# One exponential per weight in the SSD scan of prompt groups, decay sums through DRAM, dt and decays inside the convolution, norms by log and exp

### What does this kernel compute?

```python
def rmsnorm(x, g):
    y = xf * lax.rsqrt(jnp.mean(xf * xf, axis=-1, keepdims=True) + RMS_EPS)
    return y * g
def ssd_scan(x, dt, A, Bm, Cm, h0):                # chunks of T = 128 tokens, 32 heads of 64, 8 groups of 4 heads
    cs = jnp.cumsum(dtc * A, axis=2)
    seg = cs[:, :, :, None] - cs[:, :, None]
    lmat = jnp.exp(jnp.where(causal, seg, -jnp.inf))
    cb = jnp.einsum('bclgn,bcsgn->bclsg', Cc, Bc)
    w = cb[..., None] * lmat * dtc[:, :, None]
    y_diag = jnp.einsum('bclsgr,bcsgrp->bclgrp', w, xc)
    states = jnp.einsum('bcsgn,bcsgr,bcsgrp->bcgrpn', Bc, jnp.exp(cs[:, :, -1:] - cs) * dtc, xc)
    # h <- h * exp(cs[-1]) + states, chunk by chunk; y = y_diag + C h exp(cs)
def ssd_mixer(...):
    dt = jax.nn.softplus(dt_raw + dt_bias)         # x, B, C: 4-tap causal conv, then SiLU
    y = (y + D_skip * xs) * jax.nn.silu(z)
    yg = yg * lax.rsqrt(jnp.mean(yg * yg, axis=-1, keepdims=True) + RMS_EPS)   # per group of 256
    return (yg * norm_w) @ w_out
```

### Which lines change?

The dt product moves ahead of the z and x products, and softplus, dt*A, the decay sums and their exponentials move into the first steps of the convolution. The decay sums of the blocks go as rows to DRAM and come back with heads and tokens along one partition per block. In the scan of prompt groups, two products per 4 heads (a mask of -1e30, then the selected row spread over the partitions) give the sums; 16 exponentials of 128 columns per step subtract the column's sum and add log dt through the bias, so one multiplication by C*B gives the weight, and x*dt, the spread of dt*A and the masking of C*B are gone. All weight multiplications are now on VectorE. The loops have 3 turns of lookback in place of 12, the y transposes are bf16, one VectorE operation writes them back, and y is stored in zs. Every norm takes rsqrt as exp(-0.5 log), on ScalarE alone, and table loads stand where the stages change. The samples' scan keeps its old form apart from the norm.

```diff
-        return ([((u, c), "w_in", 0, 8, c * 512, 512) for c in cols] + [((u, 12), "w_in", 0, 8, 6144, 32)]
+        dt = [((u, 12), "w_in", 0, 8, 6144, 32)]
...
-                e.activation(s[:, 1:2], s[:, 0:1], AF.Sqrt, bias=EPS, scale=1.0 / D).then_inc(*n_rt.inc((u, blocks[n])))
+                e.activation(s[:, 1:2], s[:, 0:1], AF.Ln, bias=EPS, scale=1.0 / D).then_inc(*n_rt.inc((u, blocks[n], "ln")))
+                e.wait_ge(*n_rt.at((u, blocks[n], "ln")))
+                e.activation(s[:, 2:3], s[:, 1:2], AF.Exp, scale=-0.5).then_inc(*n_rt.inc((u, blocks[n])))
...
+        for b in range(NB):
+            for kt in range(8):
+                m = e.matmul(PS[5][:, b * 32:(b + 1) * 32], hT[:, kt, b * 128:(b + 1) * 128], wv[:, kt, :], start=kt == 0, stop=kt == 7)
+        m.then_inc(*dt_mm.inc((u, NB - 1)))
...
+            if step == 5:
+                prep_pe(e, u)
...
+        e.activation(dts[:], dts[:], AF.Exp).then_inc(*dt_exp.inc(u))
+        e.wait_ge(*dt_exp.at(u))
+        e.activation(dts[:], dts[:], AF.Ln, bias=1.0).then_inc(*dt_ln.inc(u))
+        if gi >= G0 - 1:
+            e.wait_ge(*dt_ln.at(u))
+            e.activation(lndt[:], dts[:], AF.Ln, bias=1e-30).then_inc(*dt_ln.inc((u, "ln")))
+        e.preload_act_table_set(SILU)
...
+            if step == 6:
+                prep_act(e, u)
+        e.preload_act_table_set(LNEXP)
...
+                e.tensor_tensor(sa[:], dts[:], Abc[:].unsqueeze(1).to_broadcast([128, NB, 32]), ALU.mult).then_inc(*p_a.inc(u))
+            if step == 8:
+                prep_dve(e, u)
...
+                e.wait_ge(*p_cs.at(u))
+                e.dma_start(out=csd[0:nb].rearrange("b h l -> h b l"), in_=csT[:, 0:nb, :]).then_inc(*cs_st.dma(u))
...
+                e.wait_ge(*cs_st.at(u))
+                e.dma_start(out=csr[0:nb, :], in_=csd[0:nb].rearrange("b h l -> b (h l)")).then_inc(*cs_ld.dma(u))
...
+    def prep_pe(e, u):
+        e.wait_ge(*p_a.at(u))
+        if u[1] >= G0 - 1:
+            for i, b in enumerate(blocks_of(u)):
+                for w, lhs in enumerate((tri, ugt, ones)):
+                    e.matmul(PS[6][:, i * 96 + w * 32:i * 96 + (w + 1) * 32], lhs[:], sa[:, b, :], start=True, stop=True)
+            for i, b in enumerate(blocks_of(u)):
+                x = e.matmul(PS[7][0:32, i * 128:(i + 1) * 128], sa[:, b, :], tri[:], start=True, stop=True)
+            if u != US3:
...
+        e.preload_act_table_set(LNEXP)
+        e.wait_ge(*p_mm.at(u))
+        if u[1] < G0:
+            e.activation(sdec[:].rearrange("p b h -> p (b h)"), PS[6][:, 96:96 + (NB + 1) * 32], AF.Exp).then_inc(*p_act.inc((u, "state")))
+        if u[1] >= G0 - 1:
+            nb = len(blocks_of(u))
+            e.activation(dec3[:, 0:nb, :].rearrange("p b h -> p (b h)"), PS[6][:, 0:nb * 96], AF.Exp).then_inc(*p_act.inc(u))
+        e.preload_act_table_set(SILU)
...
+            e.tensor_copy(csT[:, 0:nb, :].rearrange("p b l -> p (b l)"), PS[7][0:32, 0:nb * 128]).then_inc(*p_cs.inc(u))
+            e.wait_ge(*dt_ln.at((u, "ln")))
+            e.tensor_tensor(vb[:, 0:nb, :], lndt[:, b0:b0 + nb, :], PS[6][:, 0:nb * 96].rearrange("p (b w) -> p b w", b=nb)[:, :, 0:32], ALU.subtract
+                            ).then_inc(*p_v.inc(u))
+            e.wait_ge(*p_act.at(u))
+            e.tensor_tensor(dte[:, 0:nb, :], dec3[:, 0:nb, 32:64], dts[:, b0:b0 + nb, :], ALU.mult).then_inc(*p_dte.inc(u))
...
+    def pscan_freed(u, name, k, i):
+
+        return {"tr": lambda: yp_out.at((u, k)), "yd": lambda: yd_ad.at((u, k, i)), "yo": lambda: yo_t.at((u, k, i)),
+                "st": lambda: st_ad.at((u, k, i)), "cb": lambda: w_dve.at((u, k, 3))}[name]()
...
+        for step in range(n + 4):
+            k = step
+            if k < n:
+                h0 = 16 * (k % 2)
+                for gg in range(4):
+                    if k:
+                        e.wait_ge(*d_e.at((u, k - 1, gg)))
+                    p = PS[gg][:, 0:512]
+                    e.matmul(p.rearrange("p (h l) -> p h l", h=4), ident_bf[:], negm[:].unsqueeze(1).to_broadcast([128, 4, 128]), start=True, stop=False)
+                    e.matmul(p, ident[0:nb, k // 2:k // 2 + 1].to_broadcast([nb, 128]), csr[0:nb, (h0 + 4 * gg) * 128:(h0 + 4 * gg + 4) * 128],
+                             start=False, stop=True).then_inc(*d_mm.inc((u, k, gg)))
+                p = PS[bank("cb", k, 0)]
+                if k == 0:
+                    e.wait_ge(*x_si.at((u, 31)))
+                    e.wait_ge(*x_bc.at((u, 23)))
+                for gg in range(4):
+                    g = 4 * (k % 2) + gg
+                    x = e.matmul(p[:, gg * 128:(gg + 1) * 128], BcT[:, g, cb_of(u, k)], CT[:, g, cb_of(u, k)], start=True, stop=True)
+                x.then_inc(*cb_mm.inc((u, k)))
...
+                e.wait_ge(*xD_d.at((u, k)))
+                for bk in range(2):
+                    p = PS[bank("yd", k, bk)]
+                    e.matmul(p[:, 0:512], ident_bf[:], xD[:, bk * 8:(bk + 1) * 8, :].rearrange("p h d -> p (h d)"), start=True, stop=False)
+                    for hh in range(8):
+                        h = h0 + bk * 8 + hh
+                        x = e.matmul(p[:, hh * 64:(hh + 1) * 64], WTs[k % 2][:, bk * 8 + hh, :], xs_tok[:, b, h * HD:(h + 1) * HD],
+                                     start=False, stop=hh == 7)
...
+        for step in range(n + 2):
+            k = step
+            if k < n:
+                for gg in range(4):
+                    e.wait_ge(*d_mm.at((u, k, gg)))
+                    if k:
+                        e.wait_ge(*w_dve.at((u, k - 1, gg)))
+                    for hl in range(4):
+                        h = 16 * (k % 2) + 4 * gg + hl
+                        x = e.activation(Es[gg][:, hl * 128:(hl + 1) * 128], PS[gg][:, hl * 128:(hl + 1) * 128], AF.Exp,
+                                         bias=vb[:, k // 2, h:h + 1])
+                    x.then_inc(*d_e.inc((u, k, gg)))
...
+                    e.copy(hst_bf[:, h0:h0 + 8, :], hst[:, h0:h0 + 8, :]).then_inc(*st_bf.inc((u, k, bk)))
...
+                r = sq[:, 8 + q0:12 + q0]
+                e.activation(r, sq[:, q0:q0 + 4], AF.Ln, bias=EPS).then_inc(*y_rt.inc((u, k, "ln")))
+                e.wait_ge(*y_rt.at((u, k, "ln")))
+                e.activation(r, r, AF.Exp, scale=-0.5).then_inc(*y_rt.inc((u, k)))
+                e.wait_ge(*y_rt.at((u, k)))
+                for gg in range(4):
+                    e.activation(zs[:, chunk_of(u, k), c0 + gg * 256:c0 + (gg + 1) * 256], yb[:, gg * 256:(gg + 1) * 256], AF.Identity,
+                                 scale=sq[:, 8 + q0 + gg:9 + q0 + gg]).then_inc(*y_n.inc((u, k, gg)))
...
+    def pscan_dve(e, u):
+        n = 2 * len(blocks_of(u))
+        for step in range(n + 4):
+            k = step
+            if k < n:
+                p = PS[pscan_bank(u, "cb", k, 0)]
+                for gg in range(4):
+                    e.wait_ge(*d_e.at((u, k, gg)))
+                    if gg == 0:
+                        e.wait_ge(*cb_mm.at((u, k)))
+                        if k >= 2:
+                            e.wait_ge(*yd_mm.at((u, k - 2, 1)))
+                    e.tensor_tensor(WTs[k % 2][:, 4 * gg:4 * gg + 4, :], Es[gg][:].rearrange("p (h l) -> p h l", h=4),
+                                    p[:, gg * 128:(gg + 1) * 128].unsqueeze(1).to_broadcast([128, 4, 128]), ALU.mult).then_inc(*w_dve.inc((u, k, gg)))
...
+                e.tensor_tensor(xw[:], xv, dte[:, k // 2, h0:h0 + 16].unsqueeze(2).to_broadcast([128, 16, HD]), ALU.mult).then_inc(*xw_d.inc((u, k)))
+            k = step - 3
+            if 0 <= k < n:
+                k0 = 8 * (k % 2)
...
+                e.wait_ge(*y_tr.at((u, k)))
+                e.tensor_tensor(hT[:, k0:k0 + 8, cb_of(u, k)], PSB[pscan_bank(u, "tr", k, 0)][:, 0:1024].rearrange("p (a q) -> p a q", a=8),
...
+                    e.tensor_tensor(hv, hv, dec3[:, i, 64 + h0 + bk * 8:64 + h0 + bk * 8 + 8].unsqueeze(2).to_broadcast([128, 8, HD]), ALU.mult
+                                    ).then_inc(*st_cd.inc((u, k, bk)))
+                xv = xs_tok[:, chunk_of(u, k), h0 * HD:(h0 + 16) * HD].rearrange("p (h d) -> p h d", h=16)
+                if k:
+                    e.wait_ge(*yd_mm.at((u, k - 1, 1)))
...
+                e.tensor_tensor(ybs[k % 2][:], ybs[k % 2][:], zs[:, chunk_of(u, k), c0:c0 + 1024], ALU.mult).then_inc(*y_z.inc((u, k)))
```

More of the change, by code:

```diff
@@ L110, in host_consts @@
     c["ones"] = np.ones((128, 128), np.float32)
+    c["neg"] = np.where(i[:, None] > i[None, :], -1e30, 0.0).astype(np.float32)
     x = np.arange(384) - 128
@@ L274, in build_program @@
     fms = [LS("fm", [128, T], BF16) for _ in range(3)]
+    norm_mark = LS.cur
     nS = ([LS("xn", [128, D], F32) for _ in range(3)], [LS("sqn", [128, D], BF16) for _ in range(2)])
-    LS2 = Arena(nc, ls_mark, 229000)
-    sc_p = scan_memory(LS2, 128, NB)
-    LS4 = Arena(nc, ls_mark + 4096, 229000)
+    LS4 = Arena(nc, LS.cur, 229000)
     sa = LS4("sa", [128, NB, 32], F32)
```

(158 more changed lines are left out.)

139 lines of the change are left out of this document (87 added, 52 removed).

### What does the profiler show before the change?

How to read it: one execution, slowest core, us unless ns; L and a number is a source line. 1 busy time by engine, 2 the same in 40 slices (tenths; PEclk the granted TensorE clock), 3 DMA queues, 4 the chain that set the end, 5 groups by cost and what they waited for, 6 DMA issues and landing times.

```text
span 5209.6 us, 71395 instructions; the slowest of 8 cores (5170.0 to 5209.6 us)
## 1 busy us (share of the span) xinstructions
PE 3678.3 (71%) x19960; PEld 1949.5 (37%) x19960; DVE 2983.1 (57%) x4520; ACT 2258.6 (43%) x5603; POOL 1808.9 (35%) x1309
## 2 busy tenths in 40 slices
PE   3877877968862588459797467887377885385665
PEld 2333434434331344334343433444333443342433
DVE  1755764674571275736466646558554748463374
ACT  2533633544441354445354444444453634552333
POOL 0331430431352043535044533135531225541162
PEclk9887887978985699779799678898788898696656
DMA  7792321321547433006332014132024231036595
GB/s 162 136 204 98 106 102 62 121 98 64 148 126 146 138 118 106 25 33 170 98 134 98 1 57 158 66 125 82 1 89 142 92 118 50 1 130 153 194 301 186
DMA packets 187875, 577.61 MB, mean 111 GB/s; under 512 B 36096, under 2 KB 115233, under 8 KB 132705
## 3 DMA queue, kind: packets, MB, share of 16 engines
q1 hardware_dynamic: 130450, 514.25, 29.3%
q0 software_dynamic: 57040, 58.79, 8.2%
HBM read 542.72 MB, written 93.13 MB: 122 GB/s over the span
## 4 chain that ended last, share of the span: by engine, by line
PE 39%; DVE 16%; issue 16%; ACT 11%; DMA 10%; POOL 6%; SPq 1%; DVEq 0%; ACTq 0%; POOLq 0%
PE psb L554 13%; PE psb L877 8%; PE psb L702 5%; DVE st L1101 4%; DVE ft L936 2%; PE psb L1002 2%; DMA ring<-w_up 2%; PE psb L1292 2%; DVE hT L517 2%; ACT PT L802 2%; DMA ring<-w_dn 2%; POOL xD L1559 1%; DMA ring<-wscr 1%; PE psb L490 1%; PE psb L1024 1%
## 5 line engine op out<-in xcount | busy, mean ns | idle before, releaser
L877 PE MATMUL psb<-hT,ring 128*128 128x512 bf16 (+1 forms) x4928 | 960.6, 359 | 57.2 <-DVE hT L517 20.8
L929 DVE SCALAR_TENSOR_TENSOR ft<-U,fcw,ft 128x512 f32<-128x512 f32 (+1 forms) x616 | 641.1, 1041 | 65.9 <-DVE ft L936 2.3
L877 PEld LDWEIGHTS psb<-hT,ring 128*128 128x128 bf16 x4928 | 449.5, 102 | 565.8 <-issue 73.5
L1101 DVE SCALAR_TENSOR_TENSOR st<-U,scw,st 128x512 f32<-128x512 f32 x696 | 552.1, 846 | 182.5 <-POOL st L1128 181.1
L954 POOL TENSOR_SCALAR ft<-U,fcw 128x512 f32<-128x512 f32 (+1 forms) x308 | 384.4, 1251 | 700.7 <-ACT U L913 694.4
L554 PE MATMUL psb<-ring,actb 128*128 128x512 bf16 (+1 forms) x2200 | 516.8, 400 | 85.3 <-ACT U L913 62.3
L1128 POOL TENSOR_SCALAR st<-U,scw 128x512 f32<-128x512 f32 x232 | 351.0, 1513 | 611.1 <-ACT U L1070 608.0
L507 ACT ACTIVATE sqn<-xg 128x1024 bf16<-128x1024 f32 (+1 forms) x117 | 123.3, 1054 | 938.6 <-DVE small L534 747.6
L566 DVE TENSOR_TENSOR xg<-xg,psb 128x512 f32<-128x512 f32 (+1 forms) x202 | 126.5, 681 | 663.5 <-PE psb L554 663.4
L947 POOL TENSOR_TENSOR actb<-actb,ft 128x512 bf16<-128x512 bf16 (+1 forms) x308 | 391.6, 1273 | 260.6 <-DVE ft L929 252.5
L936 DVE SCALAR_TENSOR_TENSOR ft<-U,fcw,ft 128x512 f32<-128x512 f32 (+1 forms) x616 | 430.9, 700 | 81.1 <-POOL ft L954 59.2
(11 more groups left out here) (274 smaller groups left out, 6209.9 us busy)
## 6 DMA issues: line engine op xcount, KB each, us to landing
ring<-wscr SPq DMA_DIRECT2D x341, 1024.0 KB, 4.8
wscr<-ring SPq DMA_DIRECT2D x53, 1024.0 KB, 9.5
ring<-w_up POOLq DMA_DIRECT2D x22, 1024.0 KB, 27.0
xg<-xp SPq DMA_DIRECT2D x32, 512.0 KB, 8.9
h0n<-sssm SPq DMA_DIRECT2D x16, 1024.0 KB, 10.6
o_sssm<-hnew SPq DMA_DIRECT2D x16, 1024.0 KB, 7.2
ring<-w_in POOLq DMA_DIRECT2D x12, 1024.0 KB, 21.8
ring<-w_dn POOLq DMA_DIRECT2D x10, 1024.0 KB, 22.1
```

Source lines behind the costliest of these rows:

```text
L877: x = e.matmul(PS[j % 4][:, 0:Tn], wv[:, kt, q * 128:(q + 1) * 128], hT[:, kt, 0:Tn], start=kt == 0, stop=kt == 7)
L929: e.scalar_tensor_tensor(t[:], u_tile(m, j)[:, 0:Tn], wj[:, 0:1], t[:], op0=ALU.mult, op1=ALU.add).then_inc(*u_t0.inc((u, j)))
L1101: e.scalar_tensor_tensor(t[:], U3[j % 5][:, k:k + T], wj[:, k:k + 1], t[:], op0=ALU.mult, op1=ALU.add).then_inc(*x_t[k].inc((u, j)))
```

### How fast was the old version?

| what | before |
|---|---|
| time, median of 3 runs (lowest, highest) | 5252.77 us (5215.62, 5425.56) |
| the profiled execution's own time; its span | 5211.15 us; 5209.6 us |
| PE, DVE, ACT, POOL busy, share of the span | 71%, 57%, 43%, 35% |
| chain that ended last, by engine | PE 39%, DVE 16%, issue 16%, ACT 11%, DMA 10%, POOL 6% |
| the four whole scans, end of the convolution to first projection | 197.5, 193, 194, 195 us |

### What happened to the run time?

The edit saved 6.6% of the run time.

The time fell from a median of 5264.19 us to 4900.83 us; the ratio is 0.9336, with a 95% interval of 0.9249 to 0.9423. The ratio goes by the fast runs alone and so is not the quotient of the two medians: of each kernel one run of four (5425.56 and 5161.42 us) was slow, and in such a run the cores of a die get a lower clock. The profiled executions, spans of 5209.6 and 4901.4 us, are 308 us apart, and it is these two that can be laid side by side.

The account below looks back on a forecast made before the run. A serial step of 13.5 us, with ScalarE's circle about 13 and VectorE's work 11 to 13, was to bound the scan. Gains of 280, 33, 20 and 35 less 24 made about 345 us, giving 4890 us, range 4790 to 5000.

Parts of the forecast that it names:

- start and drain: Ends of each whole scan: added to eight steps of 108 us, they were to give 125 to 130 us.
- The four whole scans: Prompt scans: about 70 us less in each of four, 280 us in all.
- 3 us more per group in the convolution: Convolution with VectorE full: early dt product, decays and table loads cost about 3 us in each of 8 groups, 24.
- a circle over ScalarE: New scan step: exponentials, weight product, state sums, state's copy and four normalizations form a chain of about 13 us.
- its way to lose: Scan: four PSUM banks, in-order queues and f32 products make steps about 27 us; time near 5310 us; slower chance 0.03.
- The step: New scan: 13.5 us per step, so 8 steps are 108 us.
- Softplus and decays under the convolution: Groups 0 to 2: softplus and decays leave the chain behind the convolution, saving 11 us each, 33 in all.
- Group 3: SSD stage of group 3: a gain of about 20 us.
- The norms: Some 22 norms lose a table load of 1.28 us and a reciprocal's handoff, saving about 35 us.

### Why was the prediction right, and where it was not?

The main cause of the measured outcome is the scan of the prompt groups. Its step was a closed chain of waits (a circle: each turn starts when the one before ends) over ScalarE and GpSimd, 21.2 us in the mean, and became one of 15.1 us. The four whole SSD stages lost 272 of the 308 us between the two profiled executions. Of the first scan's 69 us, eight shorter steps give 49, and start and drain, which fell from 28 to 8 us, the other 20. The shorter start and drain go with loops of 3 turns of lookback in place of 12, which no run tested alone.

- **The four whole scans, forecast 280 us less, against 3 us more per group in the convolution.** The scans lost 282 us: each took 126 to 129 us, where 125 to 130 had been forecast, after 198 to 200. The part of these stages ahead of the scan grew by 2.4 to 3.1 us each, which leaves the 272. The reading of the old scan as one circle with table loads and GpSimd's products in it held. The chain that ended last shows one turn of it, 22.69 us from one exponential to the next, with both table loads, x*dt, x*D and the state's decay on GpSimd in it:

```profile
2171.32 0.60 ACT E L1379
...
2178.45 1.28 ACT L1402
...
2180.74 1.29 ACT ybh L1406 x3
2182.04 1.28 ACT L1379
2183.34 0.61 ACT E L1379
...
2185.30 2.35 POOL xdt L1558
2187.64 2.84 POOL xD L1559
2190.48 2.01 POOL hst L1568 x2
...
2194.01 0.60 ACT E L1379
```

- **What was in the circle, by taking it out.** With the table loads and the reciprocal alone taken out of the kernel before, a stage lost 18.3 us; with x*dt alone left out, 10.1 us; with both, 28.3 us. The other 40 us of the 68 that a stage lost come from the new form as a whole (one exponential per weight, no spread of dt*A, no masking, no weight products on GpSimd, short loops), which was not split by runs; by the traces about half of them lie in the step and half in start and drain.
- **What sets the new step: the forecast named the wrong engine.** It took a circle over ScalarE, 13 us, as the bound, and named f32 products at the lower clock only in its way to lose, as part of a step of 27 us. The trace shows TensorE working 105.3 of 128.4 us at a granted clock of 0.55, with VectorE waiting 44.9 us for products queued behind the f32 ones that spread the decay sums. With those sums in bf16 the step fell to 10.1 us, and with the f32 products padded with zeros from 4 to 128 rows it fell to 10.0 us at a clock of 0.87. So the forecast circle is about 10 us, and TensorE set 15.1. With two table loads per step put back on ScalarE, the step stayed at 15.1 us.
- **Why the scan still came out right.** The step was forecast at 13.5 us and was 15.1, 13 us more over eight steps; start and drain were taken as 17 to 22 us and were 8. The two errors cancel, and that is luck.
- **Softplus and decays under the convolution, forecast 33 us in groups 0 to 2.** These stages lost 11.3, 9.1 and 9.9 us, 30 in all, with the 3 us per group that the forecast charged for the convolution already in it. Group 3, forecast at 20 before that charge, lost 7.7.
- **The norms, forecast 35 us: this term was mis-sized.** Attention, FFN and sample stages changed by 2 us together, in the wrong direction; in the mean of all eight cores they lost 9 us. With the new norms and table loads alone put into the kernel before, they lost 2 us. The forecast counted the load of 1.28 us that falls away once per norm and left out what comes instead: log and exp on ScalarE, two operations of 0.20 us per block, 0.29 us apart. With four blocks in a row on ScalarE most of the load is paid back: VectorE normalizes the first block 1.25 us earlier than before, counted from the first square (3.09 and 1.84 us), and the fourth 0.41 us earlier (7.63 and 7.22 us). From the norm's first square to the first product behind it took 12.96 us before (1976.11 to 1989.07) and 12.42 after (1935.43 to 1947.85).

The norm before, and the first block of the same norm after, on ScalarE's timeline:

```profile
1977.33 1.28 ACT L500 ACT_TABLE_LOAD   x1
1978.63 0.20 ACT L500 ACTIVATE small<-small 128x1 f32<-128x1 f32 x1
1978.74 1.04 ACT L507 ACTIVATE sqn<-xg 128x1024 bf16<-128x1024 f32 x1
```

```profile
1936.67 0.20 ACT L525 ACTIVATE small<-small 128x1 f32<-128x1 f32 x1
1936.96 0.20 ACT L527 ACTIVATE small<-small 128x1 f32<-128x1 f32 x1
1937.10 1.06 ACT L534 ACTIVATE sqn<-xg 128x1024 bf16<-128x1024 f32 x1
```

- **The sum.** About 345 us were forecast: 280 for the scans, 53 for softplus and decays, 35 for the norms, less 24 for the convolution. The SSD stages lost 310 us, as forecast without the norms; the norms gave nothing, and the profiled pair shows 308. The 4890 us were taken from the middle of 5211 and 5253 us, some 20 us above the profiled execution, which hides more than half of what the norms were over-counted by. So the closeness of 4890 to the measured median of 4900.83 us is in part luck.

### What carries over to other kernels?

Price a new step on every engine at the clock that the stage really gets, not only on the engine that looked critical before: here another engine, taken to be off the path, stood above the circle that was forecast (15.1 us a step against about 10). What a removed wait is worth depends on the circle that it stands in: two table loads per step, with a reciprocal's handoff, were worth 18.3 us of a stage in the old scan, and two loads alone 4.2 us in the new one. A product that spreads a few rows over all partitions is worth a test with zero rows added, or with a narrower type, when the stage's granted clock is low: either took the kernel here from 4900.83 to about 4757 us (the padding in one run).

### What did the runs show of the hardware?

TensorE became busier in the scan and its clock fell: 80 of 197.5 us at 0.67 before, 105 of 128.4 us at 0.55 after. The same f32 products with 4 of 128 rows filled ran mostly at the lower of the two levels (1.2 GHz, 2.07 us a pair), and padded with zeros to 128 rows mostly at the higher (2.4 GHz, 1.02 us a pair), with a mean of 0.87 in the scan. With the sums in bf16, still in 4 rows, the clock stayed at 0.56. The Trainium skill (TensorE: Matmul & The Clock Gate, Part 1) says that the clock is set by how busy the engine has recently been; here busy time alone does not order the runs, since the scan with 62 of 91.8 us busy had 0.87, and those with 67.8 of 93 and 105 of 128.4 had 0.56 and 0.55. Between the padded products and the f32 ones of 4 rows, only the rows were changed.

A table load shows as 1.28 us. The Trainium skill (ScalarE: Activation LUTs, What ACT_TABLE_LOAD costs) gives the same 1283 ns and adds a drain, to about 2.66 us for a switch. In the old scan the second load of a step starts 0.01 us after the operation ahead of it ends (2180.74 + 1.29, 2182.04), and the exponential starts 1.30 us after the load does (2183.34), so no drain of that size was seen on its path.
